# Index scores of a sparse-attention block: two 64-row heads multiplied in turn from their own row halves

### Which function is being tuned?

```python
N_IDX_HEADS = 8
IDX_DIM = 64
...
q_idx = rope(q_idx.reshape(bsz, seq_len, N_IDX_HEADS, IDX_DIM), pos)
k_idx = rope(k_idx[:, :, None, :], pos)[:, :, 0, :]
...
dots = jnp.einsum("bqhd,bsd->bqhs", qib.astype(jnp.float32), k_idx_f) * (IDX_DIM ** -0.5)
score = jnp.einsum("bqh,bqhs->bqs", wb.astype(jnp.float32) * (N_IDX_HEADS ** -0.5),
                   jax.nn.relu(dots))
visible = key_pos[None, :] <= qpos[:, None]
score = jnp.where(visible[None], score, -jnp.inf)
...
vals, idx = lax.top_k(score, top_k)
```

### What was edited?

The eight heads are taken in pairs, one pair to a tile. Each head of a pair is multiplied over its own 64 rows alone, of the queries as of the keys: the even head over the rows 0 to 63, the odd head over 64 to 127. The two heads alternate for each piece of 512 keys and write to units of their own, both of which are asked for ahead of the pair. The halo's product is as before, taken out of the loop. The memset of the zero rows stays, since the halo's queries are read from the same tensor.

```diff
-                for h in range(NI + 1):
-                    b = begin(f"DOT{h}")
-                    if h == NI:
-                        pe.wait_ge(lq_ready, 1)
+                for j in range(NI // 2):
+                    banks = [begin(f"DOT{2 * j + e}") for e in range(2)]
                     for s in range(2):
                         keys = slice(META + 512 * s, META + 512 * (s + 1))
-                        if h < NI:
-                            mm = nc.tensor.matmul(ps[:, b + s, :], qi_rot[:, h // 2, h % 2, 2:A], kk[:, NKV, keys], start=True, stop=True)
-                        else:
-                            mm = nc.tensor.matmul(ps[0:HR, b + s, :], lq, kk[:, NKV, keys], start=True, stop=True)
-                    mm.then_inc(full(f"DOT{h}"), 1)
+                        for e in range(2):
+                            rows = slice(64 * e, 64 * e + 64)
+                            mm = nc.tensor.matmul(ps[:, banks[e] + s, :], qi_rot[rows, j, e, 2:A], kk[rows, NKV, keys], start=True, stop=True)
+                            if s:
+                                mm.then_inc(full(f"DOT{2 * j + e}"), 1)
+                b = begin(f"DOT{NI}")
+                pe.wait_ge(lq_ready, 1)
+                for s in range(2):
+                    keys = slice(META + 512 * s, META + 512 * (s + 1))
+                    mm = nc.tensor.matmul(ps[0:HR, b + s, :], lq, kk[:, NKV, keys], start=True, stop=True)
+                mm.then_inc(full(f"DOT{NI}"), 1)
```

### Where does the old version spend its time?

One profiled execution on the slowest core, in us unless ns is written; L12 is line 12 of the kernel. 1 busy time (PEld: TensorE's weight loads), 2 busy tenths in 40 slices (PEclk: granted clock), 3 DMA queues, 4 the chain that ended last, 5 costly groups with the idle time before them and its releaser, 6 DMA issues.

```text
span 1159.6 us, 17258 instructions; the slowest of 8 cores (1151.1 to 1159.6 us)
## 1 busy us (share of the span) xinstructions
PE 1056.3 (91%) x6947; PEld 918.8 (79%) x6947; DVE 655.9 (57%) x1218; ACT 401.7 (35%) x753; POOL 226.1 (19%) x346
## 2 busy tenths in 40 slices
PE   1799999999999879998889998899999599999997
PEld 1278999789997878876768877398889477999997
DVE  1744312355522779987666462699979942136431
ACT  3253322434523689887433241300000234010001
POOL 1000000000002499900060000038883000000000
PEclk9899999999999999999879999799999888999999
DMA  9734222133231000000190029053038400799940
GB/s 270 257 146 162 92 76 99 64 109 110 84 92 42 1 1 2 1 1 1 37 293 1 1 80 344 17 167 124 1 118 281 160 1 1 248 293 332 334 160 19
DMA packets 23789, 133.94 MB, mean 116 GB/s; under 512 B 4032, under 2 KB 4880, under 8 KB 18464
## 3 DMA queue, kind: packets, MB, share of 16 engines
q1 hardware_dynamic: 23200, 132.32, 34.0%
q10 hardware_dynamic: 288, 0.54, 0.2%
q0 software_dynamic: 224, 0.01, 0.1%
HBM read 131.80 MB, written 0.52 MB: 114 GB/s over the span
## 4 chain that ended last, share of the span: by engine, by line
PE 29%; DVE 12%; DMA 6%; issue 1%; POOL 1%; ACT 1%; POOLq 0%; SPq 0%; DVEq 0%; ACTq 0%
PE ps L1723 7%; PE ps L1541 7%; DVE relu_dots L2217 4%; PE ps L1955 3%; DMA weight_ring<-in_up 3%; PE ps L1858 3%; DMA own_rope_tables<-in_own_rope 2%; DVE conv_T L2288 2%; PE ps L1929 2%; DVE conv_sums L2288 2%; PE ps L1825 1%; PE ps L1736 1%; POOL w_out_low L117 1%; DMA w_out<-in_w_out 1%; PE ps L1890 1%
## 5 line engine op out<-in xcount | busy, mean ns | idle before, releaser
L549 DVE TENSOR_TENSOR w_in_low<-w_in_ring,w_in_high 128x1024 fp32r<-128x1024 f32 (+2 forms) x52 | 61.2, 1186 | 155.8 <-ACT w_in_high L438 155.3
L359 PE MATMUL ps<-w_in_high,h_split 128*128 128x256 f32 x672 | 146.1, 285 | 0.0
L359 PEld LDWEIGHTS ps<-w_in_high,h_split 128*128 128x128 f32 x672 | 114.3, 194 | 0.1
L1723 PE MATMUL ps<-own_h_T,weight_ring 128*128 128x130 f32 (+1 forms) x704 | 89.7, 291 | 4.2 <-DVE own_h_T L2136 4.2
L1723 PEld LDWEIGHTS ps<-own_h_T,weight_ring 128*128 128x128 f32 x704 | 88.6, 197 | 5.3 <-DVE own_h_T L2136 4.5
L364 PE MATMUL ps<-h_split,w_in_high 128*128 128x512 f32 (+2 forms) x288 | 82.5, 394 | 1.6 <-DVE h_split L542 1.6
L438 ACT CAST w_in_high<-w_in_ring 128x1024 fp32r<-128x1024 f32 (+2 forms) x52 | 52.8, 1019 | 80.0 <-DMA w_in_ring<-in_w_in 79.6
L1723 PE MATMUL ps<-h_T,weight_ring 128*128 128x130 f32 x640 | 72.7, 275 | 5.7 <-DMA weight_ring<-in_up 5.7
L1723 PEld LDWEIGHTS ps<-h_T,weight_ring 128*128 128x128 f32 x640 | 72.0, 190 | 6.4 <-issue 6.4
L364 PEld LDWEIGHTS ps<-h_split,w_in_high 128*128 128x128 f32 (+2 forms) x288 | 52.1, 181 | 16.2 <-issue 1.8
L359 PE MATMUL ps<-w_in_low,h_split 128*128 128x256 f32 x224 | 64.0, 286 | 0.0
(11 more groups left out here) (433 smaller groups left out, 2363.8 us busy)
## 6 DMA issues: line engine op xcount, KB each, us to landing
weight_ring<-in_win SPq DMA_DIRECT2D x12, 2048.0 KB, 9.5
w_in_ring<-in_w_in SPq DMA_DIRECT2D x44, 512.0 KB, 4.3
weight_ring<-in_up SPq DMA_DIRECT2D x11, 2048.0 KB, 14.2
down_side<-in_down SPq DMA_DIRECT2D x10, 704.0 KB, 15.3
w_mod_shift_scale<-in_w_mod SPq DMA_DIRECT2D x3, 2048.0 KB, 26.3
weight_ring<-in_down SPq DMA_DIRECT2D x3, 1408.0 KB, 9.0
w_mod_gate<-in_w_mod SPq DMA_DIRECT2D x4, 1024.0 KB, 7.3
w_out<-in_w_out SPq DMA_DIRECT2D x2, 2048.0 KB, 14.0
```

What stands on the lines that cost most here:

```text
L359: mm = nc.tensor.matmul(ps[:, b + i // 2, WIDE * (i % 2):WIDE * (i % 2 + 1)], h[:, k, P * i:P * (i + 1)], w, start=start, stop=stop)
L549: nc.vector.tensor_tensor(w_tile(w_parts_in[1], v, k0, k1), w_tile(w_ring, v, k0, k1), w_tile(w_parts_in[0], v, k0, k1).bitcast(F32), ALU. ...
L1723: mm = nc.tensor.matmul(ps[:, b + j // 2, width * (j % 2):width * (j % 2 + 1)], w[:, k, P * j:P * (j + 1)], x[:, k, first:first + width], ...
```

### How long did it take before?

| | |
|---|---|
| median of 3 runs | 1161.26 us (1161.21 to 1178.85) |
| profiled execution | 1161.91 us; span of its slowest core 1159.6 us |
| busy, share of the span | PE 91%, PEld 79%, DVE 57%, ACT 35%, POOL 19% |
| index products, L1825 | 32 passes from 729.84 us on; 7.7% of the chain between 690 and 900 us |
| granted clock of TensorE, 710 to 730 us | 0.85 of full speed |
| granted clock, 730 to 748 us | 0.88 |
| granted clock, 748 to 780 us | 0.95 |

### What happened to the run time?

The kernel needs nearly the same time, 0.22% less.

| | before | with the change |
|---|---|---|
| median | 1161.28 us | 1158.52 us |
| ratio, 95% interval | | 0.9978 (0.9970 to 0.9985) |
| profiled execution; span of its slowest core | 1161.91; 1159.6 us | 1158.97; 1156.7 us |

The kernel is 0.22% faster, about 2.5 us by the ratio; 4.3 us were forecast.

What follows compares the result with a forecast made beforehand. TensorE bounds the index-head chain, then VectorE would; halo masking starts 4.6 us earlier, of which about 4.3 us reaches the end, from 1161.28 us before. Predicted 1157.0 us, range 1153.0 to 1161.2 us.

Steps and rivals of the forecast that it cites:

- The row halves overlap: Index-head products on TensorE: two row halves overlap as the index-key product's column halves do; heads 0 and 1 ready near 733.5 us.
- The bound moves to VectorE: Weighted sum of the index heads: VectorE becomes the bound at 1.3 us a head, ending near 744.8 us against 748.4 before.
- The halo sum at full clock: Halo sum behind the index heads: 1.95 us, ending near 746.4 us, so its masking starts 4.6 us earlier than 751.04.
- Nearly all of the gain reaches the end: Behind the halo mask: VectorE's top-k search is a serial chain and TensorE follows, so about 4.3 us reaches the end.
- The forecast's own branch with half clock: Halo sum: if TensorE's clock halves after idling some 2.7 us, the sum takes about 1.8 us more; gain 2.9 us.

### Why the direction was right and the gain too large

The main cause of the 2.5 us: two heads of 64 channels, each multiplied over row halves of its own, pass through the array at the same time. A pair of heads (eight passes of 512 columns) took 1.99 us at full clock, where one head alone, padded to 128 rows, had taken 1.71 us. All 32 passes were through 10.3 us after the first on the slowest core, waits for the next engines included, against 16.20 us before. With the 128-row padded products put back, pairs kept, the 32 passes took 16.84 us, the way from the first product to the mask of the halo scores 21.1 us (20.9 before, 17.9 with the change), and the gain was gone (1160.7 us, before 1160.4). The Trainium skill, "TensorEngine Tiling (Array Packing)", section "Theoretical Speedup", gives up to 2x for a contraction of 64 or less. The trace agrees: 1.99 us a pair against 1.89 us for the four passes of one 128-row product of the same columns.

Point by point:

- **The row halves overlap.** Forecast from the column halves of the index-key product (64 passes of 260 columns in 6.9 us); right: the passes start two at a time, and a pair takes 1.99 us.
- **The bound moves to VectorE.** Right: VectorE adds seven heads without a break, and TensorE waits for free units. Its pace was put at 1.3 us a head and was 1.39 us, which is 0.5 us more over six heads. Each addition lasts 1.285 us; the code has it wait for the one before to report, which would account for the rest, but no run leaves that wait out. The first addition began a little earlier than forecast, so head 7 ended 15.4 us after the first product on the slowest core (736.25 + 9.65 - 730.49) and 15.2 us on core 2, against 15.0 by the forecast. The Trainium skill, "TensorEngine Tiling (Array Packing)", section "PSUM Bottleneck", says that tiling speeds up TensorE but not the emptying of PSUM. Here the bound is one step further: ScalarE empties a unit in 1.02 us, and then waits some 0.36 us a head for VectorE to free a buffer.
- **The halo sum at full clock: the step that failed.** The halo sum is the product that weights and sums the relu of the two halo tokens; the mask of the halo scores waits for it. The forecast saw that TensorE would idle 2.7 us ahead of it and named the fall to half clock, with 2.9 us left of 4.6, but put the full-clock 1.95 us into its sum without a row for it. Measured: idle 2.67 us on the slowest core, and a halo sum of 3.45 us; it was slow on six of eight cores, and again on six of eight in a second profile. On the slowest core the way from the first product to the halo mask was 18.3 us. Without the 1.50 us that the halo sum was longer it would have been 16.8 us (an estimate), and 16.6 was forecast. The mean over the cores fell from 20.9 to 17.9 us: 3.0 us, not 4.6; 0.3 us of that gap is there because the forecast was counted on a core that had taken 21.2 us.
- **The half clock at the start of the products differs too.** Around the first products it lasted from about 3 to about 6 us, by core and run, and this alone moves the way from the first product to the halo mask by about 1 us. So cores are best compared at like starts. With 3.4 us of it, the two cores whose clock held through the halo sum took 16.5 and 16.7 us and one whose clock fell took 18.2 us; before the change such cores took 20.6 to 20.7 us. That 16.5 and 16.7 lie so near the forecast 16.6 is in part luck, since the forecast was counted on a core with 4.5 us of half clock at the start.
- **The clock as cause.** Filling the idle stretch with three products that compute nothing of use kept the granted clock at 1.00, cut the halo sum back to 1.95 to 1.98 us on all eight cores, took the 1.60 us wait ahead of the halo mask away (0.20 us was left on six cores), and brought the way from first product to halo mask from 17.9 to 16.7 us (17.8 to 16.8 on another chip). So 1.0 to 1.2 us of the missing gain is the clock's; against the kernel before, the gain there is then 4.2 us. At the end it gave 1.5 us by medians of undisturbed executions (1159.6 to 1158.0), which the intervals of the ratios don't establish.
- **The kernel before had a fall of the clock too**, from about 751.4 to 754.8 us on its slowest core, but under a projection that VectorE's search hides. The change moved the idle time and with it the fall to where a product is waited for. The old place was free: with one product added there the fall was gone on six cores and stayed on two, and from the halo mask to the meta logits, the stretch with the search in it, all eight took 162.4 to 162.5 us. The time of that kernel moved by no more than its interval (0.9929 to 1.0033).
- **Nearly all of the gain reaches the end.** Right: from the halo mask to the meta logits every kernel took 162.4 to 162.5 us in the mean of its cores, and TensorE's wait for the search was 3.5 us (3.6 before). The 3.0 us that the way to the halo mask became shorter and the 2.5 to 2.8 us at the end agree within the interval (1.7 to 3.5 us).
- **Time and range.** 1157.0 us was forecast and 1158.5 came, inside 1153.0 to 1161.2. The forecast's own branch with half clock, a gain of 2.9 us, would have given 1158.4.

### What carries over to other kernels?

Where two products of 64 rows each are padded to 128, give them row halves of their own and separate banks, as here, and the pair costs about what one did; but count the gain only down to the next engine's pace, here 1.39 us a head of VectorE against 1.71 us of TensorE. A faster TensorE idles more between dependent products: look which product comes first behind the new idle stretch, since that one may run at half clock, and if it is on the chain, cost it so or keep TensorE busy until then. On several cores that start a stage at different moments, judge such a change by the stage's length on every core; starts 10 us apart and loads at the end hide 3 us in a single span.

### What did the hardware show unexpectedly?

- The order of the two heads in the source did not matter: with the even head's four passes written ahead of the odd head's four, eight passes took 1.99 us as well, and the first sixteen 5.45 us instead of 5.40. The Trainium skill, "TensorE: Matmul & The Clock Gate", section "The mechanism", says that matmuls keep strict program order. If the passes were executed in the order written, the odd head's first could not start before the even head's fourth, 1.29 us in, and the pair would take about 3.2 us (an estimate from 0.43 us a pass and 1.89 us for four). Either the built order differs from the source's, which no row shows, or the measurement contradicts it; this stays open.
- The same idle stretch of 2.6 to 2.8 us was followed by a fall of the clock ahead of or inside the halo sum on six cores, and only about 3 us after it on the other two (core 2: full clock from 737 to 740 us). In the kernel before, an idle stretch of 1.2 us was followed by a fall as well, some 2.3 us after its end on the slowest core. The granted clock of one core can't be foretold from the length of the idle stretch alone.
